# Output projection fused with residual, norm and FFN up-projection: weight slots in three pairs, token sums moved among the last joins, second-half residual squares summed on TensorE

## The edit

Output weights of step `n` go to slots `2 (n % 3)` and the next (three pairs instead of two), so a load waits for step `n - 3`. The weight sums keep two buffers and wait for step `n - 2`; those of step 6 move ahead of the first half's residual adds on GpSimd. The two mean squares of the first half stand one product later (after products 31 and 45). The four token sums for the up-projection's first half, which stood behind the last join, now stand between the last three joins. The up weights of unit 0 are loaded later, and the weight sums of unit 1 use a buffer of the output stage and wait for step 6 alone. For the second half, the squares of the residual are no longer added by GpSimd: TensorE takes each of the eight squares with a ones matmul into the same PSUM sum, one after each product from product 6 of up step 0 to product 6 of up step 1. The second half's inverse root lies in SBUF instead of PSUM, and each scaling of it is one operation instead of two.

```diff
@@ buffers
-    sq2 = [[z89[:, HALF * i:HALF * (i + 1)] for i in range(2)], sq[0:2]]
+    sq2 = [z89[:, HALF * i:HALF * (i + 1)] for i in range(2)]
-    mix_q = [Quarters(m, (2 * i, 2 * i + 1), [block4(A[:, 1536 * i + 512 * x:1536 * i + 512 * (x + 1)]) for x in range(3)])
-             for i in range(2)]
-    rst = ps[:, 6:8, 0:NH]
+    A = [[block4(A[:, 1536 * i + 512 * x:1536 * i + 512 * (x + 1)]) for x in range(3)] for i in range(2)]
+    mix_q = [Quarters(m, (2 * (n % 3), 2 * (n % 3) + 1), A[n % 2]) for n in range(KD)]
+    mean = ps[:, 6:8, 0:NH]
+    rst = [mean, F[:, 7168:7168 + HALF].rearrange("p (n t) -> p n t", t=NH)]
+    up_q1 = Quarters(m, (0, 1), A[0])
+    FIRST_ADD = 6
@@ loads
-                    slot = 2 * (n % 2) + x
+                    slot = 2 * (n % 3) + x
-            for n in range(2, N_MIX):
-                sp.wait_ge(made, 7 * (n - 1))
+            load_mix(2)
+            for n in range(3, N_MIX):
+                sp.wait_ge(made, 7 * (n - 2))
                 load_mix(n)
-                if n == 3:
-                    load_up(up_q[0].slots, 0)
+            sp.wait_ge(made, 7 * (N_MIX - 2))
+            load_up(up_q[0].slots, 0)
             keep_x2(0)
@@ TensorE
+            def add_residual_square(k):
+                if k == 0:
+                    pe.wait_ge(ss_out, 3)
+                pe.wait_ge(sq2_ok, KD + k + 1)
+                for q in range(2):
+                    ins = pe.matmul(ps[:, 6 + q, 0:NH], ones, sq[k % 4][:, NH * q:NH * (q + 1)], start=k == 0,
+                                    stop=k == KD - 1)
+                ins.then_inc(ss2_mm, 1)
-                    if g == 30:
+                    if g == 31:
                         pe.wait_ge(pre, 1)
                         pe.wait_ge(acc_ok, 1 + KD)
                         mean_square(0)
-                    if g == 44:
+                    if g == 45:
                         pe.wait_ge(acc2_ok, KD - 1)
                         mean_square(0)
-                    if n == 1 and j == 4:
-                        pe.wait_ge(acc2_ok, KD - 1 + KD - 3)
-                        pe.wait_ge(m_ok, 2 * KD)
-                        mean_square(1, [(sq2[1][x], sq2_ok, 2 * KD - 1 + x) for x in range(2)])
+                    if 0 <= 7 * n + j - FIRST_ADD < KD and n < 2:
+                        add_residual_square(7 * n + j - FIRST_ADD)
@@ ScalarE, residual_squares
-                if k >= 2:
-                    act.wait_ge(acc2_ok, (KD - 1) * h + max(1, k - 2))
-                elif h:
+                if h == 0 and k >= 2:
+                    act.wait_ge(acc2_ok, max(1, k - 2))
+                elif h and k == 0:
                     act.wait_ge(ss_mm, 3)
-                act.activation(sq2[h][k % 2], m.x2T[:, k, halves[h]], ACT.Square).then_inc(sq2_ok, 1)
+                elif h and k >= 4:
+                    act.wait_ge(ss2_mm, k - 3)
+                act.activation(sq[k % 4] if h else sq2[k % 2], m.x2T[:, k, halves[h]], ACT.Square).then_inc(sq2_ok, 1)
@@ VectorE
             def inverse(n):
-                dve.wait_ge(ss_mm, n + 1)
-                dve.tensor_scalar(rst, rst, EPS, None, ALU.add).then_inc(ss_out, 1)
+                r = rst[n // 2]
+                if n < 3:
+                    dve.wait_ge(ss_mm, n + 1)
+                else:
+                    dve.wait_ge(ss2_mm, KD)
+                dve.tensor_scalar(r, mean, EPS, None, ALU.add).then_inc(ss_out, 1)
                 dve.wait_ge(ss_out, n + 1)
-                dve.reciprocal(rst, rst).then_inc(r_ok, 1)
+                dve.reciprocal(r, r).then_inc(r_ok, 1)
...
+                if late == 25:
+                    dve.wait_ge(h_ok, KD)
+                    sums(tokens(m.hT, 0), up_t[0], f_right, 0, (0,))
+                if late == 26:
+                    sums(tokens(m.hT, 0), up_t[0], f_right, 0, (1,))
+                if late == 27:
+                    sums(tokens(m.hT, 0), up_t[0], f_right, 0, (2, 3))
...
-            dve.wait_ge(h_ok, KD)
-            sums(tokens(m.hT, 0), up_t[0], f_right, 0)
...
             def scale_prompt(k):
-                v = m.x2T[:, k, prompt[1]]
-                dve.tensor_tensor(v[:, 0:NH], v[:, 0:NH], ps[:, 6, 0:NH], ALU.mult)
-                dve.tensor_tensor(v[:, NH:], v[:, NH:], ps[:, 7, 0:NH - ST], ALU.mult).then_inc(m_ok, 1)
+                v, r = m.x2T[:, k, prompt[1]], F[:, 7168:7168 + HALF - ST]
+                dve.tensor_tensor(v, v, r, ALU.mult).then_inc(m_ok, 1)
@@ GpSimd
             def mix_sums(n):
-                q = mix_q[n % 2]
+                q = mix_q[n]
+                if n >= 2:
+                    pool.wait_ge(made, 7 * (n - 1))
...
             mix_sums(5)
+            mix_sums(6)
             for k in range(1, KD):
-                add_residual_square(0, k)
+                add_residual_square(k)
             add_square(8)
             add_square(9)
-            mix_sums(6)
+            mix_sums(7)
             add_square(10)
             add_square(11)
-            mix_sums(7)
             up_sums(0)
             add_square(12)
             add_square(13)
-            pool.wait_ge(made, G_MIX)
+            pool.wait_ge(made, 7 * (N_MIX - 1))
             up_sums(1)
             gate(0)
-            for k in range(1, KD - 2):
-                add_residual_square(1, k)
             gate(1)
```

More of the change, by code:

```diff
@@ L2720, in stage_mix_and_up @@
     l0 = m.loads
-    l1 = [l0[s] + (KD // 2 if s < 4 else 0) for s in range(SLOTS)]
+    l1 = [l0[s] + (3 if s < 4 else 2) for s in range(SLOTS)]
     F = m.big[:, ZU * T:]
@@ L2773, in stage_mix_and_up @@
                                   m.sem("roots_ready"))
+    ss2_mm = m.sem("second_half_mean_squares")
     m_ok, x2_ok, sq2_ok, acc2_ok = (m.sem("mix_tiles_scaled"), m.sem("residual_ready"), m.sem("residual_squares"),
@@ L2814, in _ @@
                 load_x(i)
-            for n in range(2, N_MIX):
-                sp.wait_ge(made, 7 * (n - 1))
+            load_mix(2)
+            for n in range(3, N_MIX):
+                sp.wait_ge(made, 7 * (n - 2))
                 load_mix(n)
-                for i in {2: (4,), 3: (5, 6), 4: (7, 8), 5: (9,), 6: (10, 11)}.get(n, ()):
+                for i in {3: (4,), 4: (5, 6), 5: (7,), 6: (8, 9), 7: (10, 11)}[n]:
                     load_x(i)
-                if n == 3:
-                    load_up(up_q[0].slots, 0)
+            sp.wait_ge(made, 7 * (N_MIX - 2))
+            load_up(up_q[0].slots, 0)
             keep_x2(0)
@@ L2875, in mean_square @@
                 ins.then_inc(ss_mm, 1)
+            def add_residual_square(k):
[6 more added lines that the diff above has]
+                ins.then_inc(ss2_mm, 1)
             for n in range(N_MIX):
-                s, q = n // 4, mix_q[n % 2]
+                s, q = n // 4, mix_q[n]
                 b11, b12, b21, b22 = tokens(m.merged, s)
@@ L2881, in _ @@
                 for slot in q.slots:
-                    pe.wait_ge(m.w_in[slot], 16 * (l0[slot] + n // 2 + 1))
+                    pe.wait_ge(m.w_in[slot], 16 * (l0[slot] + n // 3 + 1))
                 for j, (w, cols) in enumerate(((q.a11, b11), (q.a12, b21), (q.s2, t2), (q.s1, t1), (q.s3, b12),
@@ L2946, in up_step @@
                         mean_square(1, [(sq[(LATE + x) % 4], sq_ok, LATE + x + 1) for x in range(2)])
-                    if n == 1 and j == 4:
-                        pe.wait_ge(acc2_ok, KD - 1 + KD - 3)
-                        pe.wait_ge(m_ok, 2 * KD)
-                        mean_square(1, [(sq2[1][x], sq2_ok, 2 * KD - 1 + x) for x in range(2)])
+                    if 0 <= 7 * n + j - FIRST_ADD < KD and n < 2:
+                        add_residual_square(7 * n + j - FIRST_ADD)
             up_step(0, 0, up_q[0])
-            up_step(1, 0, up_q[1])
+            up_step(1, 0, up_q1)
             up_step(2, 1, up_q[0])
-            up_step(3, 1, up_q[1])
+            up_step(3, 1, up_q1)
             with pe.Fori(0, KF // 2 - 1) as it:
@@ L2971, in root @@
                 act.wait_ge(r_ok, n + 1)
-                act.activation(rst, rst, ACT.Sqrt).then_inc(rt_ok, 1)
+                act.activation(rst[n // 2], rst[n // 2], ACT.Sqrt).then_inc(rt_ok, 1)
             def residual_squares(h, k):
                 act.wait_ge(x2_ok, 9 * h + k + 1)
-                if k >= 2:
-                    act.wait_ge(acc2_ok, (KD - 1) * h + max(1, k - 2))
-                elif h:
+                if h == 0 and k >= 2:
+                    act.wait_ge(acc2_ok, max(1, k - 2))
+                elif h and k == 0:
                     act.wait_ge(ss_mm, 3)
-                act.activation(sq2[h][k % 2], m.x2T[:, k, halves[h]], ACT.Square).then_inc(sq2_ok, 1)
+                elif h and k >= 4:
+                    act.wait_ge(ss2_mm, k - 3)
+                act.activation(sq[k % 4] if h else sq2[k % 2], m.x2T[:, k, halves[h]], ACT.Square).then_inc(sq2_ok, 1)
             def modulate(h, k):
@@ L3055, in _, with sums @@
         def _(dve):
-            def sums(src, t, done, base):
```

(46 more changed lines are left out.)

## The program it belongs to

```python
    mix = (m_a * y_a + m_b * y_b) @ w_out          # 1024 x 1024
    x = x + ga1 * rmsnorm(mix, g_post_mix)
    h = rmsnorm(x, g_pre_ffn) * (1 + sc2) + sh2
    f = (jax.nn.silu(h @ w_ff_gate) * (h @ w_ff_up)) @ w_ff_down
```

## Baseline

| | us |
|---|---|
| median of three runs (2338.09 to 2354.73) | 2341.14 |
| the profiled execution, its own time | 2343.8 |
| its span | 2342.2 |
| TensorE matmul busy | 2138.5 (91%) |
| VectorE busy | 935.7 (40%) |
| GpSimd busy | 533.3 (23%) |
| ScalarE busy | 447.0 (19%) |

### Its profile

The page is one execution under the profiler, slowest core; times in us unless marked ns, Lnnn a source line. Parts: engine busy times, 40 slices in busy tenths (PEclk is TensorE's granted clock), DMA queues, the critical chain, the costliest instruction groups (busy, mean ns, idle before and its releaser), DMA issues. The chain is left out here.

```text
span 2342.2 us, 32082 instructions
## 1 busy us (share of the span) xinstructions
PE 2138.5 (91%) x11998; PEld 1751.2 (75%) x11998; DVE 935.7 (40%) x1817; ACT 447.0 (19%) x982; POOL 533.3 (23%) x498
## 2 busy tenths in 40 slices
PE   3789999897778988999999998799999999999996
PEld 3677888675445555788888786688888888888885
DVE  1444211664345655522121336833333333533544
ACT  0242000232235555200000023300100100000001
POOL 3103211013221111522121256133223223000121
PEclk9889999897789999999999999899999999999998
DMA  8432121755410000111111143111111111122422
GB/s 238 119 79 95 37 54 37 199 111 166 119 50 2 1 1 1 37 40 33 47 33 45 60 119 95 56 36 54 36 41 49 36 48 42 50 86 81 155 86 88
DMA packets 247966, 161.61 MB, mean 69 GB/s; under 512 B 34659, under 2 KB 238981, under 8 KB 247790
## 3 DMA queue, kind: packets, MB, share of 16 engines
q1 hardware_dynamic: 234108, 142.52, 22.0%
q0 software_dynamic: 3600, 14.78, 1.8%
q10 hardware_dynamic: 10146, 2.80, 0.6%
HBM read 147.52 MB, written 16.71 MB: 70 GB/s over the span
## 5 line engine op out<-in xcount | busy, mean ns | idle before, releaser
L3171 DVE TENSOR_TENSOR big<-big,ps 128x264 f32<-128x264 f32 x308 | 131.8, 429 | 349.9 <-PE ps L2852 348.3
L2852 PE MATMUL ps<-hT,ring 128*128 128x264 f32 x1056 | 254.2, 391 | 13.4 <-ACT hT L2985 7.1
L3460 PE MATMUL ps<-big,ring 128*128 128x264 f32 x1056 | 240.6, 388 | 2.5 <-PEq L3688 2.5
L2852 PEld LDWEIGHTS ps<-hT,ring 128*128 128x128 f32 x1056 | 203.7, 193 | 49.9 <-ACT hT L2985 7.5
L2852 PE MATMUL ps<-big,ring 128*128 128x264 f32 x960 | 231.9, 390 | 4.3 <-PEq L3688 4.3
L3460 PEld LDWEIGHTS ps<-big,ring 128*128 128x128 f32 x1056 | 201.9, 191 | 37.5 <-issue 2.9
L210 PE MATMUL ps<-hT,ring 128*128 128x264 f32 x912 | 213.6, 392 | 3.9 <-PEq L3688 2.5
L2852 PEld LDWEIGHTS ps<-big,ring 128*128 128x128 f32 x960 | 183.7, 193 | 35.9 <-issue 4.7
L210 PEld LDWEIGHTS ps<-hT,ring 128*128 128x128 f32 x912 | 175.7, 193 | 36.4 <-issue 4.1
L210 PE MATMUL ps<-big,ring 128*128 128x264 f32 x816 | 184.7, 386 | 0.0
L210 PEld LDWEIGHTS ps<-big,ring 128*128 128x128 f32 x816 | 155.2, 190 | 26.4
(11 more groups left out here) (460 smaller groups left out, 2929.7 us busy)
## 6 DMA issues: line engine op xcount, KB each, us to landing
ring<-in_w_ada SPq DMA_DIRECT2D x44, 512.0 KB, 5.5
ring<-in_w_in SPq DMA_DIRECT2D x34, 512.0 KB, 5.1
ring<-in_w_ff_down SPq DMA_DIRECT2D x16, 1024.0 KB, 5.2
ring<-in_w_ff_gate SPq DMA_DIRECT2D x22, 512.0 KB, 4.0
ring<-in_w_ff_up SPq DMA_DIRECT2D x22, 512.0 KB, 5.2
ring<-in_w_out SPq DMA_DIRECT2D x16, 512.0 KB, 5.2
ring<-in_w_ff_down SPq DMA_DIRECT2D x8, 768.0 KB, 4.5
x_kept<-big SPq DMA_DIRECT2D x2, 2112.0 KB
```

The costliest lines, as they stand in the source:

```text
L2852: ins = pe.matmul(ps[:, b, 0:NH], w[:, k, :], cols[:, k, :], start=k == 0, stop=k == 3)
L3171: dve.tensor_tensor(to, x, ps[:, bank[j], 0:NH], ALU.add).then_inc(f_joined, 1)
L3460: ins = pe.matmul(ps[:, bank(n, j), 0:NH], w[:, k, :], cols[:, k, :], start=c == 0 and k == 0, stop=c == 2 and k == h - 1)
```

## Timing with the edit

New time over old: 0.9933, so faster.

Over 20 runs of each kernel the median is 2338.61 us after and 2350.86 us before. The ratio on record is 0.9933, with a 95% interval of 0.9914 to 0.9952 (the two medians alone make 0.9948). On the 2341.14 us stated above 0.9933 is 2325.5 us, or 11 to 20 us less by the interval. The runs of both kernels fall into two groups about 14 us apart, and taken group by group the medians are 13.4 us (2338.09 to 2324.74) and 13.8 us (2354.06 to 2340.24) lower after the change.

The account below looks back on a forecast made before the run. The prediction took TensorE to bound the stage, losing time only in waits. About 13 us from the output projection, with the second half nearly cancelling, made 14 us: 2341 - 14 = 2327 us, range 2318 to 2337.

Parts of the forecast that it names:

- 13 us from the projection: Output projection: with its waits nearly gone and fewer slow records, up step 0 should begin about 13 us earlier.
- the two waits: TensorE in the output projection: 8.12 us for step 6's weight sums would go, and nearly all of 2.55 us for the first mean square.
- gains and prices nearly cancel: Second half, up to up step 2: savings on VectorE against added TensorE work and a longer last wait, nearly cancelling.
- residuals free of GpSimd's adds: Second half on VectorE: a residual that took 1.68 us should take 0.73, five times over.
- a pair of square sums: Second half on TensorE: eight pairs instead of three, at about 1 us a pair.
- the last wait grows: TensorE ahead of up step 2: with nothing left to cover inverse, root and first modulations, from 7 to about 10.5 us.
- the token sums: Head of the second half's chain: four sums of about 2.2 us each leave it, saving a few us more.
- the 5 us from the spared adds: Second half: VectorE's residuals, no longer beside GpSimd's adds, save some 5 us.
- The feared way to slower: GpSimd's weight sums slow VectorE's residuals; mean squares and pairs wait, the projection's gain is lost, added pairs cost 5 us: 2346 us.

## Looking back

### Why the prediction was right in its sum, and where a step missed

**The main cause.** The change gains 14.0 us in the stage, 13.2 of it in the output projection, where TensorE no longer waits for GpSimd. Before the change TensorE stood 8.12 us for the weight sums of output step 6, which were behind seven residual adds and two square adds on GpSimd, and 2.55 us for the first mean square. With the sums of step 6 put back behind the adds, the changed kernel's projection took 119.21 us instead of 109.54, and the 8.12 us wait returned; with the first mean square put back by one product it took 112.99 us, and the 2.55 us wait returned. That is 9.67 + 3.45 = 13.1 of 13.2 us. The forecast (13 us from the projection, 14 in all, 2327 us) held: the ratio of 0.9933 makes 2325.5 us of the 2341.14 us.

**Waits cost more than their length.** Behind the two returned waits the next eight records took 3.89 and 3.38 us instead of 1.98. In the run with the sums put back, the granted clock was 1.00 ahead of the long wait, 0.67 over the wait and 0.50 (1.2 of 2.4 GHz) in the 4.3 us behind it. The Trainium skill ("TensorE: Matmul & The Clock Gate", "What's actually happening") has the gate let through half of the clock when TensorE has been idle and all of it when busy; the trace agrees, with 0.50 behind the wait and 0.99 in the next stretch.

Of the 13.2 us, the waits of the projection make 9.0 (11.7 us before, 2.7 after) and slow records the other 4.2. The prediction added the two waits and 1.9 us of slow records behind the long one, 12.6 us in all. It did not count the 1.7 us of slow records behind the first wait, nor the 0.74 us that stayed of that wait, nor the new 0.92 us for a transpose. These nearly cancel, so that the sum came so close is in part luck.

**What the prediction left out: the third pair of slots.** It gave the whole gain of the projection to the order on GpSimd and the place of the mean square. The kernel before with just these two edits gained 8.0 of the 13.2 us: with two pairs, the weights of step 6 are loaded only after step 4, and GpSimd waited 7.83 us for them with the residual adds behind it. A transpose of x then waited 4.87 us, where after the change two wait 0.92 and 1.07 us. With the records behind it (6.08 us for sixteen, 3.76 after the change), this is where the other 5.2 us went. So the order needs the earlier weights to be worth its 13 us; this is read from the waits, as the order and the third pair were not run together without the rest.

**The second half: the sum was right, two of its terms were not.** The prediction had gains and prices nearly cancel, and the half went from 47.18 to 46.43 us. It was right that residuals free of GpSimd's adds take 0.73 instead of 1.68 us, that a pair of square sums costs about 0.9 to 1.1 us, and that the last wait grows (to 10.64 us, forecast 10.5). The term mis-sized was the token sums, "a few more" microseconds: put back behind the last join they cost 0.40 us, no more than the half varied with its code unchanged. Among the joins they run beside GpSimd's weight sums for the next step, at 1.99 to 2.35 us each, where the same sums alone took 1.25. They were moved, not shortened. The scalings, each now one operation of 0.67 us instead of two of 0.42 and 0.39, were not tried by themselves.

The other term is the 5 us from the spared adds. VectorE did gain it: the last residual ended 25.6 us after the first up product instead of 33.5. But TensorE was placed to sum one square after each product, at 2.67 us a step, while the squares came every 1.6 us or so; the last one lay ready for 8.5 us, until the last product of up step 1 was done. With the adds put back on GpSimd the half took 45.53 us, so what VectorE gained was all spent again. With the same pairs packed behind earlier products (and the last inverse after join 1) it took 40.87 us. The prediction saw that the last pair stood behind the last product, but booked that as the price of summing on TensorE; the runs show it to be the price of the places.

How the gain reached TensorE was also left out. Before, TensorE waited 3.02 and 3.29 us in up step 1 for VectorE to empty PSUM banks, with 3.1 us of slow records behind; after, these waits are gone, and with the adds put back on GpSimd one of 4.89 us returns. The 9.4 us were spent on five more pairs (4.5 us), the longer last wait (3.6 us) and the first pair's wait (0.68 us), and about 0.7 us was left. The prediction had the two sides cancel, and they did, but it did not name these waits, and its term for the token sums was too large; so this sum too is right in part by luck.

**The feared way to slower did not come.** The prediction priced a way to 2346 us, by weight sums on GpSimd that slow VectorE's residuals. Step 6's weight sums do meet the first half's first residual, which took 1.57 us instead of 0.76, but the output projection then waits only 0.92 and 1.07 us for transposes (1.07 us before), and no pair but the first waits for its square.

### What to carry to other kernels

When an engine works in program order, look at what stands ahead of the instruction that the busy engine waits for: sums of 1.26 us cost 10 us here because of the adds ahead of them. Check that its inputs can be there for the earlier place too, since the order without the third pair of weight slots gave only 8.0 of 13.2 us. And when work moves onto the engine that sets the pace, place it as its inputs come and leave that engine other work to cover what follows: against the adds on GpSimd, the same eight pairs lost 0.9 us spread out to the last product, and gained 4.7 us packed behind earlier ones with the last inverse moved up.

### What the runs showed of the hardware

VectorE and GpSimd can slow each other, both ways. GpSimd's sums beside VectorE's token sums in the changed kernel, and the one ahead of them:

```profile
1449.77 1.27 POOL L3267 TENSOR_TENSOR big<-ring 128x512 f32<-128x512 f32 x1
1451.12 2.17 POOL L3269 TENSOR_TENSOR big<-big,ring 128x512 f32<-128x512 f32 x1
1453.24 2.30 POOL L3270 TENSOR_TENSOR ring<-ring 128x512 f32<-128x512 f32 x1
1455.50 2.28 POOL L3272 TENSOR_TENSOR big<-ring,big 128x512 f32<-128x512 f32 x1
```

Sums of 1.27 us become 2.2 to 2.3, and VectorE's of 1.25 us become 2.0 to 2.35, while VectorE's joins, which take one operand from PSUM, stay at 0.41 and 0.42 us beside them. With the adds it went one way: VectorE's residuals rose from 0.73 to 1.68 us, and GpSimd's adds stayed at 1.30 us. The Trainium skill ("SBUF — State Buffer", "Who interferes with whom") says that a VectorE instruction with two SBUF inputs contends with a GpSimd instruction that reads SBUF, and that with one SBUF input, outside its two-port modes, it does not; the rows agree on both.

The stretch itself is very steady: four kernels with the same projection took 109.52 to 109.54 us for it, though it began at times 18 us apart. What sets the start of the stage was not tried.
